# The opening of an SSD and mixture-of-experts layer, with shift and scale formed 512 columns at a time

**Profiler page.** The page is one execution under the profiler, slowest core; times in us unless marked ns, Lnnn a source line. Parts: engine busy times, 40 slices in busy tenths (PEclk is TensorE's granted clock), DMA queues, the critical chain, the costliest instruction groups (busy, mean ns, idle before and its releaser), DMA issues.

```text
span 1086.2 us, 15007 instructions
## 1 busy us (share of the span) xinstructions
PE 1029.6 (95%) x4954; PEld 819.2 (75%) x4954; DVE 894.2 (82%) x968; ACT 617.2 (57%) x598; POOL 470.8 (43%) x298
## 2 busy tenths in 40 slices
PE   2698999999999998999999999999999999999997
PEld 2586778788877876874588888888888888888883
DVE  5798983995698377786599999998999999998986
ACT  0364463355337336350477777777777767777761
POOL 1344554555365445106132442344233442344467
PEclk9699999999999999999999999999999999999999
DMA  9337424432452335678499999999999999999991
GB/s 357 106 94 280 141 78 136 135 100 93 132 172 62 120 115 183 264 253 336 137 341 383 379 366 369 388 375 376 366 359 401 373 368 366 372 378 384 359 348 78
DMA packets 99997, 283.08 MB, mean 261 GB/s; under 512 B 9864, under 2 KB 50992, under 8 KB 82687
## 3 DMA queue, kind: packets, MB, share of 16 engines
q1 hardware_dynamic: 93322, 270.65, 68.5%
q0 software_dynamic: 5264, 11.86, 2.9%
q10 hardware_dynamic: 1382, 0.21, 0.1%
HBM read 274.51 MB, written 15.73 MB: 267 GB/s over the span
## 4 chain that ended last, share of the span: by engine, by line
PE 60%; DVE 5%; issue 2%; ACT 1%; POOL 1%; DMA 0%; DVEq 0%; ACTq 0%; POOLq 0%
PE ps L1870 15%; PE ps L1872 15%; PE ps L1874 15%; PE ps L1891 2%; PE ps L1863 1%; PE ps L1854 1%; PE ps L1642 1%; PE ps L1563 1%; PE ps L1565 1%; PE ps L1564 1%; PE ps L1662 1%; PE ps L1664 1%; PE ps L1663 1%; PE ps L1820 1%; PE ps L1819 1%
## 5 line engine op out<-in xcount | busy, mean ns | idle before, releaser
L1300 DVE TENSOR_TENSOR moe_r<-moe,moe_r 128x2048 fp32r<-128x2048 f32 x180 | 412.5, 2310 | 56.8 <-ACT moe_r L886 56.8
L886 ACT ACTIVATE moe_r<-moe 128x2048 fp32r<-128x2048 f32 x180 | 344.8, 1928 | 124.2 <-PE ps L1874 119.2
L1870 PE MATMUL ps<-moe_r 128*128 128x512 f32 x720 | 211.2, 398 | 0.1
L1872 PE MATMUL ps<-moe_r 128*128 128x512 f32 x720 | 205.8, 390 | 0.0
L1874 PE MATMUL ps<-moe_r 128*128 128x512 f32 x720 | 205.5, 390 | 0.0
L561 POOL TENSOR_TENSOR ssd_r<-ssd,ssd_r 128x1024 fp32r<-128x1024 f32 x56 | 136.8, 2443 | 120.4 <-ACT ssd_r L707 116.5
L1872 PEld LDWEIGHTS ps<-moe_r 128*128 128x128 f32 x720 | 135.2, 188 | 29.1
L1874 PEld LDWEIGHTS ps<-moe_r 128*128 128x128 f32 x720 | 135.2, 188 | 29.1
L1870 PEld LDWEIGHTS ps<-moe_r 128*128 128x128 f32 x720 | 132.0, 188 | 26.7 <-DVE moe_r L1300 0.8
L1563 PE MATMUL ps<-ssd_r 128*128 128x512 f32 x320 | 128.2, 401 | 2.8 <-POOL ssd_r L561 1.8
L635 POOL DMA_INDIRECT ydram<-moe,moe_i x14 | 31.1, 2225 | 224.7 <-DVE moe L1417 224.7
(11 more groups left out here) (305 smaller groups left out, 1486.8 us busy)
## 6 DMA issues: line engine op xcount, KB each, us to landing
moe<-in_moe_w_up SPq DMA_DIRECT2D x116, 1024.0 KB, 7.1
moe<-in_moe_w_down SPq DMA_DIRECT2D x64, 1024.0 KB, 8.4
ssd<-in_ssd_w_in SPq DMA_DIRECT2D x40, 512.0 KB, 4.0
ssd<-in_ada_w SPq DMA_DIRECT2D x30, 512.0 KB, 3.9
raw<-in_moe_w_up SPq DMA_DIRECT2D x12, 1024.0 KB, 7.3
ssd<-in_ssd_w_out SPq DMA_DIRECT2D x16, 512.0 KB, 3.8
ssd<-in_ada_w SPq DMA_DIRECT2D x4, 1024.0 KB, 15.2
ydram<-both POOLq DMA_DIRECT2D x2, 2048.0 KB, 11.2
```

The costliest lines, as they stand in the source:

```text
L886: act.activation(wr[:, part_slot(i), 0, :], ring[i % RING], ACT.Identity).then_inc(s_wh, 1)
L1300: dve.tensor_tensor(wr[:, part_slot(i), 1, :], ring[i % RING], wr[:, part_slot(i), 0, :].bitcast(F32), ALU.subtract).then_inc(s_wl, 1)
L1870: mm(to[i], xh, wh[i], start=start, stop=False)
L1872: mm(to[i], xh, wl[i], start=False, stop=False)
```

**Old kernel.**

| what | value |
|---|---|
| median of three runs | 1090.14 us |
| the profiled execution's span | 1086.2 us |
| TensorE busy | 1029.6 us (95%) |
| VectorE busy | 894.2 us (82%) |
| ScalarE busy | 617.2 us (57%) |
| GpSimd busy | 470.8 us (43%) |
| moved by DMA | 283.08 MB, mean 261 GB/s |

**Reference program.**

```python
c_act = jax.nn.silu(c)
mod = c_act @ ada_w[i] + ada_b[i]                    # ada_w: 1024 x 6144
sh1, sc1, g1, sh2, sc2, g2 = (t[:, None, :] for t in jnp.split(mod, 6, axis=-1))
hin = x * (1.0 + sc1) + sh1                          # x: 512 tokens x 1024
...
z, xbc, dt = jnp.split(h @ w_in, [SSD_D_INNER, SSD_D_INNER + SSD_CONV_DIM], axis=-1)
xbc = jax.nn.silu(causal_depthwise_conv(xbc, conv_w, conv_b)).astype(f32)
dt = jax.nn.softplus(dt.astype(f32) + dt_bias)
acum = jnp.cumsum(dt * a, axis=1)                    # within a chunk; the scan follows
...
x = layer_norm(DEEPNORM_ALPHA * x + (1.0 + g1) * y, ln1_g[i], ln1_b[i])
...                                                  # router, experts, layer norm
```

**Change tried.**

`ada_w` is loaded in sixteen pieces of 512 columns of shift and 512 of scale; the first eight are summed, turned and applied to the first four chunks of x before the other eight are. The first piece is multiplied straight into `accA`, with no clearing, and the bias is loaded as rows, turned with the other small rows and added to the columns. x is loaded by halves of its columns, the first behind the first eight pieces. Each of the six tiles of group 0 has a stage buffer of its own and is loaded without a wait; four have split buffers of their own, the last two take over two of these; each tile has its own PSUM bank. Four tiles and the dt columns are computed in two parts, chunks 0 to 3 and chunks 4 to 7. In the dt chain a reciprocal on VectorE becomes an exponential on ScalarE, and copies and maskings go from VectorE to ScalarE; GpSimd clears `acg`'s source instead of VectorE. In the turn of a group, `acum_rows` for heads 0 and 1 come behind the transposes of x.

```diff
+        wopen = [wsplit[:, 0], wsplit[:, 1], ysplit[:, :, 2:4, :].rearrange("p s k t -> p s (k t)"),
+                 acg.rearrange("p (s g) t -> p s (g t)", s=2)]
...
-        x_bank = lambda k: 1 + k % 6
-        mod_bank = lambda p: (0, 7)[p % 2]
-        column_half = lambda a, n: a.rearrange("p (a h n) -> p a h n", a=2, h=2)[:, :, n, :]
+        half_ld = lambda h, k: (ld_adaA, ld_w + ld_raw)[h][k]
+        open_ld = [ld_u[0], ld_u[1], ld_y[1], ld_y[2], ld_y[3], ld_r]
+        x_bank = lambda k: 6 + k % 2
+        open_bank = lambda i: (0, 1, 4, 5, 6, 7)[i]
...
-            for t in range(TT):
-                sp.dma_start(oacc[:, t, :], x[0, t * P:(t + 1) * P, :]).then_inc(ld_x, 16)
-            for k in range(DC):
...
-                    for n in range(2):
-                        sp.dma_start(column_half(adaA[k], n), column_half(adaA_v[:, k, 0:2 * D], n)).then_inc((ld_adaA[k], ld_ada[1])[n], 16)
-                if k == 0:
-                    sp.wait_ge(s_acc0, 2)
-                    sp.dma_start(accA[0:1, :], ada_b[0:1, 0:2 * D]).then_inc(ld_b0, 16)
...
+            half_v = ada_w.rearrange("l (p k) (a n) -> p (l k) a n", k=DC, a=6)
+
+            def load_half(h, k):
+                sp.dma_start(adaA[h * DC + k], half_v[:, k, 0:2, h * HALF:(h + 1) * HALF]).then_inc(half_ld(h, k), 16)
 
...
+            def load_open(i):
+                sp.dma_start(open_stage[i].rearrange("p (k n) -> p k n", k=DC), w_v[:, :, x_col(0, i):x_col(0, i) + P]).then_inc(open_ld[i], 16)
+
+            load_half(0, 0)
+            load_open(0)
+            for k in range(1, DC):
+                load_half(0, k)
+            sp.dma_start(oacc[:, :, 0:HALF], x_v[:, :, 0:HALF]).then_inc(ld_y[0], 16)
+            load_open(1)
+            sp.dma_start(oacc[:, :, HALF:], x_v[:, :, HALF:]).then_inc(ld_x, 16)
+            for k in range(4):
+                load_half(1, k)
+            load_open(2)
+            load_open(3)
+            sp.wait_ge(s_adaA, 4)
+            for k in range(4, DC):
+                load_half(1, k)
+            load_open(4)
+            load_open(5)
...
+
+            pool.wait_ge(s_const, 16)
+            pool.memset(ysplit[64:128, 0, 1, :].bitcast(F32), 0.0).then_inc(s_const, 1)
+            pool.wait_ge(s_const, CONSTS)
+            open_low(0)
+            hin_low(0)
+            hin_low(2)
+            open_low(1)
+            open_low(2)
+            open_low(3)
+            pool.wait_ge(s_dth, 1)
+            pool.tensor_tensor(dtsplit[1], wdt, dtsplit[0].bitcast(F32), ALU.subtract).then_inc(s_dtpool, 1)
+            hin_low(4)
+            hin_low(6)
             pool.wait_ge(s_xtp, DC)
             pool.memset(oacc, 0.0).then_inc(s_const, 1)
+            open_low(4)
+            open_low(5)
             pool.wait_ge(s_const, CONSTS + 1)
...
+            open_high(3)
             act.wait_ge(ld_wdt, 16)
             act.activation(dtsplit[0], wdt, ACT.Identity).then_inc(s_dth, 1)
-            act.wait_ge(ld_small, 16 * 8)
-            act.activation(aneg[0:32, :], aneg[0:32, :], ACT.Exp).then_inc(s_prea, 1)
-            for k in range(DC):
-                act.wait_ge(s_hraw, k + 1)
-                act.activation(hin[:, 0, k, :], hraw[:, k % 4, :], ACT.Identity).then_inc(s_hinh, 1)
-                if k == 4:
-                    unit_high(0, 0, 1)
-            unit_high(1, 1, 1)
+            for k in range(4, DC):
+                hin_high(k)
...
-                unit_high(i + 2, i % 2, 2)
+            conv0(0, 0)
+            open_high(4)
+            act.wait_ge(s_prea, 4)
+            act.wait_ge(s_pre, 3)
+            act.activation(dtv[2][0:32], dtv[4][0:32], ACT.Exp, scale=-1.0).then_inc(s_prea, 1)
+            conv0(0, 1)
+            open_high(5)
+            act.wait_ge(s_pre, 8)
+            act.activation(ysplit[0:32, 0, 1, :], stk[0:32], ACT.Identity).then_inc(s_prea, 1)
+            act.wait_ge(s_pre, 9)
+            act.activation(dtv[1][0:32], dtv[1][0:32], ACT.Exp).then_inc(s_prea, 1)
             silu(0, 0)
             silu(0, 1)
             conv0(0, 2)
-            unit_high(4, 0, 3)
-            act.wait_ge(s_pre, 10)
-            act.activation(dtv[1][0:32], dtv[1][0:32], ACT.Exp).then_inc(s_prea, 1)
             conv0(0, 3)
-            unit_high(5, 1, 3)
+            act.wait_ge(s_unit, OPEN)
+            act.wait_ge(s_dtv, 4)
+            for g in range(G):
+                act.activation(acg[:, g, :], ysplit[:, 0, 1, :].bitcast(F32), ACT.Identity, scale=gmask[:, g:g + 1]).then_inc(s_prea, 1)
...
-            dve.wait_ge(s_acc0, 1)
-            dve.memset(accA[32:33, D:2 * D], 1.0).then_inc(s_acc0, 1)
             dve.memset(acc, 0.0).then_inc(s_accz, 1)
-            dve.memset(acg.bitcast(F32), 0.0)
-            dve.wait_ge(s_cact, 1)
-            dve.wait_ge(ld_b0, 16)
-            dve.wait_ge(s_rowp, 3)
-            dve.tensor_copy(taps, ps[:, 0, 0:120].rearrange("p (k j) -> p k j", k=5)).then_inc(s_rowc, 1)
-            dve.tensor_copy(normg32, ps[:, 0, 128:160]).then_inc(s_rowc, 1)
...
-                if k:
-                    dve.wait_ge(s_adaA, k)
-                dve.scalar_tensor_tensor(accA, adaA[k], cact[:, k:k + 1], accA, ALU.mult, ALU.add).then_inc(s_adaA, 1)
-            dve.wait_ge(s_adaA, DC - 1)
-            for n in range(2):
-                dve.wait_ge((ld_adaA[DC - 1], ld_ada[1])[n], 16)
-                half = column_half(accA, n)
-                dve.scalar_tensor_tensor(half, column_half(adaA[DC - 1], n), cact[:, DC - 1:DC], half, ALU.mult, ALU.add).then_inc(s_adaA, 1)
-
-            modcol = lambda k, a: modc[:, 4 * (k // 2) + 2 * a + k % 2:4 * (k // 2) + 2 * a + k % 2 + 1]
...
+            def column_sums(h, k):
+
+                dve.wait_ge(half_ld(h, k), 16)
+                if k:
+                    dve.wait_ge(s_adaA, DC * h + k)
+                to = accA.rearrange("p (a n) -> p a n", a=2)[:, :, h * HALF:(h + 1) * HALF]
+                if k == 0:
+                    dve.tensor_scalar(to, adaA[h * DC], cact[:, 0:1], None, ALU.mult).then_inc(s_adaA, 1)
+                else:
+                    dve.scalar_tensor_tensor(to, adaA[h * DC + k], cact[:, k:k + 1], to, ALU.mult, ALU.add).then_inc(s_adaA, 1)
+
+            def hin_raw(k):
+                dve.wait_ge(s_xtp, k + 1)
+                if k >= 4:
+                    dve.wait_ge(s_hinv if k % 2 else s_hinl, k // 2 - 1)
+                i = k // 4 * DC + k % 4
+                dve.tensor_scalar(hraw[:, k % 4, :], bank(x_bank(k)), modc[:, i + 4:i + 5], modc[:, i:i + 1], ALU.mult, ALU.add).then_inc(s_hraw, 1)
+
...
+            for h in range(2):
+                for k in range(DC):
+                    column_sums(h, k)
+                if h == 0:
...
+                dve.wait_ge(s_modp, h + 1)
+                cols = slice(DC * h, DC * (h + 1))
+                dve.tensor_tensor(modc[:, cols].rearrange("p (a k) -> p a k", a=2), ps[:, 2, cols].rearrange("p (a k) -> p a k", a=2),
+                                  modb.rearrange("p (a h k) -> p a h k", a=2, h=2)[:, :, h, :], ALU.add).then_inc(s_rowc, 1)
+                dve.wait_ge(s_rowc, 9 + h)
+                hin_raw(4 * h)
+                hin_raw(4 * h + 1)
+                hin_low(4 * h + 1)
+                hin_raw(4 * h + 2)
+                hin_raw(4 * h + 3)
+                hin_low(4 * h + 3)
...
-            dve.wait_ge(s_prea, 4)
-            step(dve.reciprocal(uv, uv))
             xbc_tile(0, 0)
+            dve.wait_ge(s_prea, 5)
             step(dve.tensor_tensor(cv, cv, uv, ALU.mult))
             step(dve.tensor_tensor(cv, cv, lv, ALU.add))
             step(dve.scalar_tensor_tensor(v, v, 0.0, cv, ALU.max, ALU.add))
-            xbc_tile(0, 1)
...
+            def mod_columns(h):
+
+                pe.wait_ge(s_adaA, DC * (h + 1))
+                if h:
+                    pe.wait_ge(s_rowc, 9)
+                for n in range(DC):
+                    j = n // 4 * DC + 4 * h + n % 4
+                    op = mm(ps[:, 2, DC * h + n:DC * h + n + 1], accA[:, j * P:(j + 1) * P], ones[:, 0:1], start=True, stop=True)
                 op.then_inc(s_modp, 1)
...
+            def open_chunks(to, wh, wl, h):
+
+                for k in range(4 * h, 4 * h + 4):
+                    pe.wait_ge(s_hinv if k % 2 else s_hinl, k // 2 + 1)
+                    mm(to, wh[:, k, :], hin[:, 0, k, :], start=(k == 0), stop=False)
+                    mm(to, wh[:, k, :], hin[:, 1, k, :], start=False, stop=False)
+                    op = mm(to, wl[:, k, :], hin[:, 0, k, :], start=False, stop=(k == DC - 1))
+                return op
+
+            def open_tile(i, h):
+
+                if h == 0:
+                    pe.wait_ge(s_ul, i + 1)
+                wh, wl = (wopen[i][:, s, :].rearrange("p (k n) -> p k n", k=DC) for s in range(2))
+                op = open_chunks(bank(open_bank(i)), wh, wl, h)
+                if h:
+                    op.then_inc(s_unit, 1)
+
+            def open_step(h):
+
+                if h == 0:
```

(174 more changed lines are left out.)

95 lines of the change are left out of this document (35 added, 60 removed).

**Outcome.** Run time stayed within half a per cent, down by 0.31%.

Over five executions each, the changed kernel took 1086.20 us (1084.08 to 1088.65) and the kernel before 1090.14 us (1087.47 to 1090.41): the ratio is 0.9969, with a 95% interval of 0.9956 to 0.9983. It is faster by 3.9 us where 12 were forecast, and outside the range. On a second chip, measured again, it took 1085.23 us against 1096.14 us (ratio 0.9900, 0.9869 to 0.9932). What moved there is the kernel before, and the experiments have to explain that too.

A forecast was written before the change was run, and what follows sets the result against it. TensorE was taken to pace the opening, with VectorE's chain the next limit. Tiles ending 14 us earlier, less 2 us for waits and low clock, gave a net gain of 12 us: 1078 us, range 1073 to 1085.

The forecast's parts named there:

- held back once: Opening, first 85 us: TensorE, 95% busy, waits only 14.45 us for the last shift and scale sums; its win passes on.
- The early matmuls: Opening: first halves of four tiles, 48 matmuls or 11 us, run ahead of dt in time TensorE spends waiting.
- the last sums come little earlier: Opening: shift and scale sums, ending near 36.5 us before, gain little; same 8 MB and as many VectorE element passes.
- dt's end near 48 us: Opening: the dt products on TensorE end near 48 us instead of 51.4.
- forecast to end near 70 us: Group 0's six tiles: 96 matmuls, 22 us, remain after dt, so they end near 70 us instead of 84.
- VectorE's chain behind dt: Opening's next limit: 14 us of taps, about 8 us of dt steps, ending near 74 us instead of near 87.
- TensorE's 14: Opening: TensorE's six tiles end 14 us earlier, near 70 us instead of 84.
- the net of 12: Whole kernel: 12 us gained, after 2 us off for waits between engines and matmuls run at low clock.
- The rival: VectorE-paced first groups or experts' DMA stream hand the win back: 1094 us; slower by over 0.3% had chance 0.05.

**Why the prediction was wrong.**

**What bounds the opening.** The prediction said that TensorE is held back once, by the column sums of shift and scale, and that what it wins there passes to all later stages. The second half is right: with GpSimd's splits of the first four tiles' weights left out, the turn of group 0 began 7.5 us sooner than in the changed kernel and the kernel took 7.5 us less. The first half is not: in the changed kernel TensorE waited 9.0 us for the first half of the sums, 5.2 us for the second, and 3.6 us more before the turn, behind VectorE's taps, after its tiles had ended near 82.5 us.

**The early matmuls.** It put the first halves of four tiles at 11 us of work done in waiting time. Right in kind and nearly in size: with the four tiles computed whole behind dt, the tiles ended 9.6 us later and the kernel took 1093.9 us instead of 1085.2.

**The step that failed: "the last sums come little earlier", dt's end near 48 us.** The prediction took the last sums to end little before 36.5 us, as in the kernel before, since the bytes and the element passes were the same. They ended at 47.3 us, the dt products at 60.9 us, and dt's result reached VectorE's chain at 61.6 us, 9 us later than in the kernel before. The tiles, forecast to end near 70 us, ended near 82.5. The prediction had counted element passes alone. Three things were missing.

- The main cause of the small gain is that GpSimd's splits of weights now lie over VectorE's sums and hold them. A sum of 1.285 us takes 2.83 us, and one of 0.74 us takes 2.87. With those splits left out, the second sums ended at 41.6 us, which is 5.7 us of the 10.8 that they came late. The dt products ended at 52.7 us, the turn of group 0 began at 81.6 us instead of 89.1, and the kernel took 1077.8 us instead of 1085.2. That this lies at the forecast of 1078 is partly luck: even there dt ended 4.7 us later than forecast, and the turn began 7.7 us sooner than in the first profile of the kernel before, not 12. On that chip the kernel before took 1096.1 us. The Trainium skill, "GPSIMD Engine Reference", section "Key points", says that GpSimd shares its SBUF interfaces with VectorE, with contention for VectorE instructions "in a 2-port perf mode or with two SBUF inputs". The trace agrees for the sums with two SBUF inputs. It also agrees in what was not held: the taps, with one input in PSUM, took 2.31 us for three while a split ran (75.28 us, kernel before). One tap is open: right behind a held cast it is recorded with 3.54 us (77.19 us, kernel before with ten filling products), and no row tells whether it was held itself or stood behind the cast.
- The halves put VectorE's work in a row: first sums to 20.4 us, a wait of 2.6 us for TensorE's columns, then shift, scale and splits to 31.3 us, and only then the second sums. This is read from the trace; no run changed the order alone.
- Even unheld, these sums cannot end at 36.5 us: 2 MB of tile weights now come ahead of the last pieces of `ada_w`. The last piece landed at 39.9 us without the GpSimd splits, where it had landed at 35.7 us in the kernel before, and the last sum ended at 41.6 us.

While TensorE waited for these sums from 42 to 47.3 us its clock fell, and the dt products ran 0.43 us apart instead of 0.23 for their first half (granted clock 0.74 over 40 to 60 us, 0.91 in the run without the splits).

**VectorE's chain behind dt.** The prediction named 14 us of taps and 8 us of dt steps, 22 us in all, but put the last tap 26 us behind dt's end (48 and 74 us) and did not say what the other 4 us were. It took 28 us (60.9 to 88.9). The total was nearly right and its terms were short. By its own figures (87 and 74 us) this chain gained 13 us and not TensorE's 14, so the net of 12, which is 14 less 2, was taken from the stage that did not end last. One step of 32x512, for example, took 2.10 us at 70.66 us, over another of GpSimd's splits.

**The rival.** Handing the gain back to a chain of VectorE was named, but in the groups behind the opening. It was handed back inside the opening. The experts' stream of loads took nothing from it: in the run without the four splits the whole 7.5 us reached the end.

**Where the measured gain comes from instead.** The prediction took the time before as fixed. On other chips the same kernel before took 1087 to 1101 us, most often 1095 to 1097, while the changed one took 1084.6 to 1087.7 on the one where it was run again. Three parts of the gain were not in the forecast.

- In the kernel before, VectorE instructions near 75 us can be held behind a split and a clear of GpSimd. The one long execution that was profiled, of the kernel before with ten filling products on TensorE, shows a cast of 0.17 us taking 5.88 us there. With the splits of group 0 left out of the kernel before, it took 1089.7 us instead of 1097.2, and no execution was above 1090. The change moves both sides of this race: the cast is now done at 5 us and the clear at 59 us.
- The sums no longer wait for the small loads, which landed between 13.8 and 18.2 us in the executions profiled. Taking that wait out of the kernel before brought 2.2 us, once the splits were gone.
- Two products moved behind the transposes in each group: with them put back, the changed kernel took 1.4 us more, with overlapping ranges (1086.0 to 1089.9 against 1084.6 to 1087.7).

The first comparison, 3.9 us, met only executions of the kernel before at 1087.5 to 1090.4 us; the last two parts add up to 3.6 us. They were measured on other chips, and that they make up the 3.9 us was not shown. That the first chip ran into the long executions less often by chance, or for a reason of its own, stays open.

**What to carry to other kernels.**

When work is moved forward into an engine's waiting time, look at what VectorE and GpSimd then do in the same microseconds. An elementwise pass with two SBUF inputs did not take its own duration when it started during a split of GpSimd: each sum of 1.285 us that did so ended 1.08 us after the split. Time the kernel before as often as the changed one and look at its spread; the two clusters some 6 us apart came from a race between two engines here, and it was found in a profile by one instruction of unusual length. Cut in halves, a chain of sum, turn and apply has the wait between its engines twice (2.6 and 3.7 us for TensorE's columns here).

**What the runs showed that was not expected.**

- Less than 10 ns on either side of the start of a GpSimd split made 0.17 us or 5.88 us of the same cast. The long one outlasted the split and ran to the end of the GpSimd clear behind it. Who starts first does not decide every hold: in that same execution a pass of 0.68 us started 0.45 us ahead of a split and took 3.40 us. A clear alone did not hold the VectorE pass that began 40 ns behind it (kernel before, 77.58 and 77.62 us, 0.68 us); why the two differ was not tried.
- A granted clock of 1.00 can stand for a stretch in which the profile holds no record of the clock. With the early halves left out, the profile shows 1.00 from 20 to 60 us. But its first clock record is at 53.4 us, and the dt products before that stand 0.43 us apart, which is the lower of its two levels, and 0.23 us apart after it:

```profile
52.37 0.63 PE L1640 MATMUL ps<-ssd_r 128*32 128x512 f32 x1
52.79 0.63 PE L1641 MATMUL ps<-ssd_r 128*32 128x512 f32 x1
...
53.53 0.39 PE L1640 MATMUL ps<-ssd_r 128*32 128x512 f32 x1
53.76 0.40 PE L1641 MATMUL ps<-ssd_r 128*32 128x512 f32 x1
```

The spacing of the matmuls is the surer reading of the clock.
